# Wide adaLN units, half of a low-half pass on GpSimd, and constant matmuls in TensorE's waits

**Profiler page.** How to read it: one execution, slowest core, us unless ns; L and a number is a source line. 1 busy time by engine, 2 the same in 40 slices (tenths; PEclk the granted TensorE clock), 3 DMA queues, 4 the chain that set the end, 5 groups by cost and what they waited for, 6 DMA issues and landing times.

```text
span 1206.7 us, 20351 instructions
## 1 busy us (share of the span) xinstructions
PE 1146.5 (95%) x7426; PEld 694.5 (58%) x7426; DVE 882.4 (73%) x1376; ACT 591.5 (49%) x1084; POOL 113.1 (9%) x118
## 2 busy tenths in 40 slices
PE   4999999999997999999999999999899998999996
PEld 2545555555544458544444444487555586888885
DVE  4796978879688777778787889647566668655554
ACT  5685575747766424533332322227355454554542
POOL 0003123050601003000000000002000000000000
PEclk8999999999996999999999999999999998999998
DMA  9424240322314243355646456422311214555562
GB/s 386 153 100 140 71 140 35 107 89 78 145 62 183 105 180 135 137 212 189 228 163 230 162 193 240 161 72 76 135 70 70 71 36 140 209 207 191 188 205 80
DMA packets 24535, 174.07 MB, mean 144 GB/s; under 512 B 2720, under 2 KB 2720, under 8 KB 5536
## 3 DMA queue, kind: packets, MB, share of 16 engines
q1 hardware_dynamic: 18432, 128.24, 29.3%
q0 software_dynamic: 4608, 33.56, 7.8%
q10 hardware_dynamic: 1440, 11.53, 2.6%
HBM read 172.27 MB, written 1.05 MB: 144 GB/s over the span
## 4 chain that ended last, share of the span: by engine, by line
PE 84%; DVE 9%; ACT 3%; issue 2%; DMA 1%; SPq 0%; DVEq 0%; ACTq 0%
PE bank L1801 22%; PE bank L1802 22%; PE bank L1803 22%; PE bank L1977 2%; PE bank L2007 2%; PE bank L2018 1%; DVE hl L1065 1%; PE bank L2280 1%; PE bank L1992 1%; PE bank L2294 1%; DVE arena L1460 1%; DVE wl L996 1%; DMA arena<-wada 1%; DVE arena L1463 1%; PE bank L1832 1%
## 5 line engine op out<-in xcount | busy, mean ns | idle before, releaser
L1801 PE MATMUL bank<-hh,wh 128*128 128x512 f16 (+1 forms) x1136 | 384.7, 339 | 6.7 <-DVE hl L1085 2.2
L1802 PE MATMUL bank<-hl,wh 128*128 128x512 f16 (+1 forms) x1136 | 384.1, 338 | 0.0
L1803 PE MATMUL bank<-hh,wl 128*128 128x512 f16 (+1 forms) x1136 | 384.1, 338 | 0.0
L996 DVE SCALAR_TENSOR_TENSOR wl<-raw,wh 128x1024 f16<-128x1024 f32 x220 | 264.8, 1215 | 155.9 <-ACT wh L433 151.6
L433 ACT ACTIVATE wh<-raw 128x1024 f16<-128x1024 f32 x220 | 226.1, 1044 | 260.9 <-PE bank L1803 214.8
L1801 PE MATMUL bank<-arena,wh 128*128 128x256 f16 (+1 forms) x620 | 194.3, 313 | 7.0 <-DVE arena L1516 2.5
L1802 PE MATMUL bank<-arena,wh 128*128 128x256 f16 (+1 forms) x620 | 194.3, 313 | 0.0
L1803 PE MATMUL bank<-arena,wl 128*128 128x256 f16 (+1 forms) x620 | 194.2, 313 | 0.0
L1801 PEld LDWEIGHTS bank<-hh,wh 128*128 128x128 f16 x1136 | 111.8, 98 | 103.4 <-issue 27.2
L1803 PEld LDWEIGHTS bank<-hh,wl 128*128 128x128 f16 x1136 | 111.6, 98 | 86.9
L1802 PEld LDWEIGHTS bank<-hl,wh 128*128 128x128 f16 x1136 | 111.7, 98 | 81.7 <-issue 9.9
(11 more groups left out here) (281 smaller groups left out, 1397.8 us busy)
## 6 DMA issues: line engine op xcount, KB each, us to landing
raw<-wgu SPq DMA_DIRECT2D x44, 1024.0 KB, 4.8
arena<-wadaT POOLq DMA_DIRECT2D x32, 1024.0 KB, 5.0
raw<-wdn SPq DMA_DIRECT2D x16, 896.0 KB, 4.7
raw<-wxg SPq DMA_DIRECT2D x12, 1024.0 KB, 4.9
arena<-wada SPq DMA_DIRECT2D x8, 1024.0 KB, 19.2
raw<-wz SPq DMA_DIRECT2D x8, 1024.0 KB, 4.7
araw<-wada ACTq DMA_DIRECT2D x8, 1024.0 KB, 4.8
raw<-wout SPq DMA_DIRECT2D x8, 1024.0 KB, 5.6
```

What stands on the lines that cost most here:

```text
L996: ve.scalar_tensor_tensor(wl[:, u.slot, a:b], raw[:, u.slot, a:b], WS, wh[:, u.slot, a:b], ALU.mult, ALU.subtract).then_inc(lo_done, 1)
L1801: pe.matmul(o, wh[:, u.slot, wsl], ahi[:, k, a:e], start=st, stop=False)
L1802: pe.matmul(o, wh[:, u.slot, wsl], alo[:, k, a:e], start=False, stop=False)
L1803: i = pe.matmul(o, wl[:, u.slot, wsl], ahi[:, k, a:e], start=False, stop=en)
```

**Timings so far.**

- median of three runs: 1205.1 us (1204.29 to 1206.32)
- profiled execution: its time, its span: 1209.0 us, 1206.7 us
- mean granted TensorE clock: 0.979
- TensorE matmul busy: 1146.5 us, 95%
- VectorE busy: 882.4 us, 73%
- ScalarE busy: 591.5 us, 49%
- GpSimd busy: 113.1 us, 9%
- chain that ended last: PE 84%, DVE 9%, ACT 3%, issue 2%, DMA 1%

**Task.**

```python
# D_MODEL 1024, 256 latent tokens and 256 context tokens, two layers
for i in range(DEPTH):
    sh1, sc1, g1, sh2, sc2, g2 = split(silu(c) @ w_ada[i] + b_ada[i], 6)      # and the same from c_ctx
    a = rmsnorm(x, norm1_w[i]) * (1 + sc1) + sh1
    m = ssd_mixer(a) if i % 2 == 0 else diff_attn(a)
    x = x + g1 * m
    x = x + g2 * swiglu(rmsnorm(x, norm2_w[i]) * (1 + sc2) + sh2)

def ssd_mixer(a):                          # layer 0
    z, xbc, dt = split(a @ w_in)           # 2048, 3072, 64 columns
    y = two chunked scans over conv(xbc)   # forward and backward, four groups of heads
    return rmsnorm(y * silu(z), gnorm_w) @ w_out     # 2048 -> 1024
```

**Change tried.**

- The adaLN units computed by TensorE are stored and loaded in another order: a unit now holds 512 columns for one half of the 1024 input channels, and was 256 columns for all of them. Two units make one output of 512 columns. `ada0` and `ada_part` do four matmuls of 512 columns where they did eight of 256; `ada0_out` evicts 512 columns once where it evicted 256 twice.
- The scan's last pass has four buffers (`n4`) in place of two, and GpSimd does the subtraction of the odd tiles.
- `keep_on0` and `keep_on` multiply constants into banks that are not read: 22, 4, 6 and 6 fp32 matmuls of 256 columns (into 32 rows) in the opening, and 4, 3, 3, 6 and 10 fp16 matmuls of 384 columns at the scan's end. The wait for `e_ok` moves ahead of the sums.

```diff
@@ sync
-            load_first(4)
             load_first(0)
+            load_first(1)
             load(Unit(U_SSD0), wxg[0, :, 0:2048])
             sp.dma_start(dtraw, wdt).then_inc(in_dt, 16)
-            for n in range(1, 4):
-                load_first(4 + n)
+            for n in range(2, ADA_FIRST):
                 load_first(n)
@@ scalar
-            def ada0_out(j):
-
-                act.wait_ge(a0_part, j + 1)
-                act.activation(apart4[:, j, :], GB[2 + j % 2][:, 0:UN], ACT.Copy).then_inc(a0_out, 1)
-
-            ada0_out(0)
+            def ada0_out(p):
+
+                act.wait_ge(a0_part, p + 1)
+                act.activation(apart4[:, p, :], GB[2 + p % 2][:, :], ACT.Copy).then_inc(a0_out, 1)
+
...
-                act.activation(gh[:, k, :], nt[:, k % 2, :], ACT.Copy).then_inc(gn_h, 1)
+                act.activation(gh[:, k, :], n4[k % 4], ACT.Copy).then_inc(gn_h, 1)
@@ vector
             for k in range(17):
                 if k < 16:
-                    if k >= 2:
-                        ve.wait_ge(gn_ok, k - 1)
-                    ve.scalar_tensor_tensor(nt[:, k % 2, :], G[:, k, :], gw[:, k:k + 1], OB[1][:, :], ALU.mult, ALU.mult).then_inc(gn_t, 1)
-                if k:
+                    if k >= 4:
+                        ve.wait_ge(gn_ok if k % 2 == 0 else gn_odd, (k - 4) // 2 + 1)
+                    ve.scalar_tensor_tensor(n4[k % 4], G[:, k, :], gw[:, k:k + 1], OB[1][:, :], ALU.mult, ALU.mult).then_inc(gn_t, 1)
+                if k % 2:
                     ve.wait_ge(gn_h, k)
-                    ve.tensor_tensor(gl[:, k - 1, :], nt[:, (k - 1) % 2, :], gh[:, k - 1, :], ALU.subtract).then_inc(gn_ok, 1)
+                    ve.tensor_tensor(gl[:, k - 1, :], n4[(k - 1) % 4], gh[:, k - 1, :], ALU.subtract).then_inc(gn_ok, 1)
@@ gpsimd
+            for k in range(1, 16, 2):
+                po.wait_ge(gn_h, k + 1)
+                po.tensor_tensor(gl[:, k, :], n4[k % 4], gh[:, k, :], ALU.subtract).then_inc(gn_odd, 1)
             ada_loads(0, ADA_OUT // 2)
@@ tensor
+            def keep_on(n, o):
+
+                for _ in range(n):
+                    pe.matmul(o[:, 0:3 * P].rearrange("p (a l) -> p a l", a=3), masks[:, 2, :], masks[:, :, :], start=True, stop=True)
+
+            def keep_on0(n):
+
+                for _ in range(n):
+                    pe.matmul(GB[0][0:32, 0:256], s2w[:, 0, :], s2w.rearrange("p k b -> p (k b)"), start=True, stop=True)
+
@@ tensor, ada_part
-                for n in range(2):
-                    for q in range(4):
-                        k = 4 * n + q
-                        i = pe.matmul(AB[32 * q:32 * q + 2, b * UN:(b + 1) * UN], s2[:, k, :], araw[:, k * UN:(k + 1) * UN],
-                                      start=(n == 0), stop=(n == 1))
+                for q in range(4):
+                    i = pe.matmul(AB[32 * q:32 * q + 2, :], s2[:, 4 * b + q, :], araw[:, q * 512:(q + 1) * 512],
+                                  start=(b == 0), stop=(b == 1))
@@ tensor, ada0
+                p, h = j // 2, j % 2
+                pe.wait_ge(in_ada[j], 16)
+                if p >= 2 and h == 0:
+                    pe.wait_ge(a0_out, p - 1)
+                for q in range(4):
+                    i = pe.matmul(GB[2 + p % 2][32 * q:32 * q + 32, :], s2w[:, 4 * h + q, :], afirst[:, j, q * 512:(q + 1) * 512],
+                                  start=(h == 0), stop=(h == 1))
+                if h == 1:
+                    i.then_inc(a0_part, 1)
@@ tensor, the opening
             pe.wait_ge(in_kp, 16)
             pe.wait_ge(s2_ok, 2)
+            keep_on0(22)
             ada0(0)
             pe.wait_ge(ssd, KC)
             ssum(0, 0)
             ada0(1)
+            keep_on0(4)
             bcast(0, 0)
             ada0_turn(0)
             ada0(2)
+            keep_on0(6)
             ada0(3)
+            keep_on0(6)
@@ tensor, the scan's end
+            pe.wait_ge(e_ok, 66)
+            keep_on(4, bank[2])
             pe.wait_ge(part_sum, 2)
             for c in range(2):
                 tile_sum(c, sqA[:, 0, c * P:(c + 1) * P], first=(c == 0))
             pe.wait_ge(ssd, SQ_G + 10)
             for c in range(4):
                 tile_sum(c, ssq[:, c * P:(c + 1) * P])
+            keep_on(3, bank[2])
             pe.wait_ge(part_sum, 4)
             tile_sum(2, sqB[:, 0, :])
             pe.wait_ge(gsq, 3)
             for j in range(4):
                 tile_sum(3, sqC[:, j, :])
+            keep_on(3, bank[2])
             pe.wait_ge(pair_sum, 1)
             for c in range(4):
                 i = tile_sum(c, sq[:, 0, c * P:(c + 1) * P], last=True)
             i.then_inc(c_ss, 1)
+            keep_on(6, bank[2])
             bcast(1, 0)
-            pe.wait_ge(e_ok, 66)
+            keep_on(10, bank[2])
...
-                    gemm(Unit(U_OUT + 2 * n + hf), banks, (gh, gl), range(8 * hf, 8 * hf + 8), 0, 15, ready=(gn_ok, 8 * hf))
+                    gemm(Unit(U_OUT + 2 * n + hf), banks, (gh, gl), range(8 * hf, 8 * hf + 8), 0, 15, by_turn=(gn_ok, gn_odd) if n == 0 else None)
```

More of the change, by code:

```diff
@@ L171, in build @@
         s2w = carve(KC * 32).rearrange("p (k b) -> p k b", k=KC)
-        apart4 = araw[:, :].rearrange("p (u f) -> p u f", u=ADA_FIRST)
+        apart4 = araw[:, :].rearrange("p (u f) -> p u f", u=ADA_FIRST // 2)
         at[0] = mark
@@ L315, in build @@
         g_ok, gl_ok, gz_ok, gsq = sem("g_ok"), sem("gl_ok"), sem("gz_ok"), sem("gsq")
-        gn_t, gn_h, gn_ok = sem("gn_t"), sem("gn_h"), sem("gn_ok")
+        gn_t, gn_h, gn_ok, gn_odd = sem("gn_t"), sem("gn_h"), sem("gn_ok"), sem("gn_odd")
+        n4 = (nt[:, 0, :], nt[:, 1, :], n32[:, 0, :], n32[:, 1, :])
         sg_ok, a32_ok, ah_ok, al_ok = sem("sg_ok"), sem("a32_ok"), sem("ah_ok"), sem("al_ok")
@@ L703, in _ @@
             cvt_half(Unit(U_SSD0), 0, 0, UF // 2)
-            ada0_out(1)
+            ada0_out(0)
             cvt_half(Unit(U_SSD0), 1, UF // 2, UF)
@@ L724, in _ @@
                 if k % 2 == 1 and k < KC - 1:
-                    ada0_out(k + 1)
-                    ada0_out(k + 2)
+                    ada0_out(k // 2 + 1)
             cvt(Unit(U_SSD0 + 1))
@@ L1691, in _ @@
             po.memset(pads, 0.0).then_inc(pads_ok, 1)
-            po.wait_ge(a0_part, ADA_FIRST)
+            po.wait_ge(a0_part, ADA_FIRST // 2)
             po.memset(pre[:, 0], 0.0).then_inc(pads_ok, 1)
@@ L1786, in _, with gemm @@
         def _(pe):
-            def gemm(u, outs, acts, ks, first, last, width=UN, hooks=None, t0=0, t1=T, ready=None, also=(), early=None, quiet=False, j0=0, inc=1, second=None):
+            def gemm(u, outs, acts, ks, first, last, width=UN, hooks=None, t0=0, t1=T, ready=None, also=(), early=None, quiet=False, j0=0, inc=1, second=None, by_turn=None):
                 ahi, alo = acts
@@ L1794, in gemm @@
                         pe.wait_ge(ready[0], ready[1] + j + 1)
+                    if by_turn is not None:
+                        pe.wait_ge(by_turn[k % 2], k // 2 + 1)
                     for m, o, a, e in [(m, o, t0, t1) for m, o in outs] + list(also):
@@ L1862, in ada0_turn @@
                     pe.wait_ge(mod_ok, p - 1)
[L1863 to L1867, removed]
+                pe.wait_ge(a0_out, p + 1)
+                for c in range(4):
+                    i = pe.matmul((YB, AB)[p % 2][:, 2 * c:2 * c + 2], apart4[:, p, c * P:(c + 1) * P], sum4, start=True, stop=True)
                 i.then_inc(a0_mm, 1)
@@ L1908, in _ @@
             i.then_inc(dt_mm, 1)
-            pe.wait_ge(a0_out, ADA_FIRST)
+            pe.wait_ge(a0_out, ADA_FIRST // 2)
             gemm(u.plus(1), [(0, GB[2][:, :]), (1, GB[3][:, :])], H, range(KC), 0, KC - 1)
@@ L2369, in _, with halved @@
             norm(N5, 2, SQ_X[5] + KC)
+def halved(w):
+    return w.reshape(2, 4, P, 512).transpose(0, 2, 1, 3).reshape(2, P, UF)
 def packed(w, units):
@@ L2446 @@
         "cols": cols, "keep": keep, "stage": stage, "xT": xT,
-        "wada": packed(a["w_ada"][0], 24)[0:ADA_PE],
+        "wada": np.ascontiguousarray(np.concatenate(
+            [halved(np.concatenate([a["w_ada"][0][:, D + p * UN:D + (p + 1) * UN], a["w_ada"][0][:, p * UN:(p + 1) * UN]], axis=1)) for p in range(4)]
+            + [halved(a["w_ada"][0][:, p * 512:(p + 1) * 512]) for p in range(ADA_FIRST // 2, ADA_PE // 2)])),
         "wadaT": np.concatenate([w.T.reshape(24, 2, P, D).transpose(0, 2, 1, 3) for w in a["w_ada"]])[ADA_PE:48],
```

**Forecast.** It took TensorE's in-order chain to bound the opening, and the sums and broadcast to be on the chain at the scan's end. 1205.1 + 4.5 (opening) - 0.5 (wide units), scan's end about zero: about 1209 us, range 1200 to 1215.

**After the run.** The kernel now needs 0.70% more time.

The kernel after the change took 1214.23 us (median of 6 runs, 1213.18 to 1215.88), the kernel before beside it 1206.01 us (6 runs, 1204.29 to 1208.66). The ratio is 1.0070, 95% interval 1.0059 to 1.0082: slower by 0.7%, some 8 us.

The account below looks back on a forecast made before the run.

Parts of the forecast that it names:

- The strongest way to the other side: Opening and scan's end: fillers fit into the waits, full clock held from 13 us, about 4 us saved in each, 1198 us; faster by over 0.2%: 0.26.
- The price of a filler: Opening: each fp32 constant matmul of 256 columns costs about 0.9 us at half clock, 0.45 at full, one after the other.
- The start of the first product: Opening: the first weight product starts at about 36 us instead of 26, behind the constant matmuls.
- The end of the opening: First weight unit: some 20 us of full-clock work against 25 before, so the opening ends about 4.5 us later.
- The scan's end: Fillers add about 3.2 us to the sums; earlier clock returns about 1.0 and 2.6 us; together about zero.
- The wide units: adaLN units of 512 columns: the same columns in all, a gain of 0.5 us at most.

**Why the prediction was right, and where its sum was off.**

**The cause.** The kernel became some 8 us slower because TensorE works in order, and the constant matmuls put into the opening (the fillers, 38 in fp32) stand ahead of the sums of squares, the broadcast and the first weight product. With all of them taken out the kernel took 1205.07 us, against 1214.23 with them and 1205.46 before the change; the first weight product started at 26.4 us instead of 35.7. The way from that start to the opening's end was the same in both, 43.1 and 43.0 us. The strongest way to the other side, that the fillers fit into the waits, failed on their length: the first 22 took 11.6 us, where TensorE had waited 2.7 us.

**The price of a filler: right.** It was forecast that an fp32 matmul of 256 columns costs 0.45 us at full clock and 0.9 at half, from a broadcast of 512 columns (2.02 us), and not the 0.12 us a record that the adaLN products seem to show, because those run four at once on groups of 32 rows. Measured: records 0.43 us apart at half and 0.21 at full clock, two records a matmul, 22 matmuls in 11.58 us. The Trainium skill, page "FP8 and Floating Point Precision", section "TensorE Precision Notes", says that a true fp32 product makes four passes through the array; the trace agrees, four times 256 columns at 2.4 GHz being 0.43 us. The Trainium skill, page "TensorE: Matmul & The Clock Gate", section "Part 3: Packing small matmuls", says that matmuls on different tiles of the array run concurrently; the trace agrees, with eight adaLN records of 512 columns in 1.0 us at full clock, where one alone would take about 0.43 (an estimate, twice the fillers' 0.21 for 256 columns).

**The start of the first product: right, with some luck.** Forecast about 36 us, measured 35.7. The first 22 fillers ended at 22.0 us and not 23, as the clock rose after 4.3 us of them; the 6 us of the forecast had no row behind them. From there to the product it took 13.6 us, where 13 were forecast, and the two errors partly cancel.

**The end of the opening: too small, twice.** This is the term that was mis-sized. The forecast had "some 20 us of full-clock work" from the first product's start to the end of its weight unit, "against 25 us before". It so credited the change with about 5 us for the full clock, and made 4.5 us of a delay of 10. In the traces that stretch took 25.4 us before and 22.3 after, so 3.1 us came back and not 5. The 20 us of work were right (TensorE was busy for 20.1 us in it), but the sum left out its waits for VectorE's low halves: 1.5 us before, which the 25 us hold, and 2.2 after. The opening of the profiled pair thus became 6.3 us longer. And the half clock was read from one profiled execution, which was not the usual one: its mean clock was 0.979, as in three of nineteen timed runs, and the sixteen others had 0.985 or more. With the opening's fillers out the same stretch took 22.3 us too, at full clock, and that kernel's time equals the time of the kernel before (ratio 0.9998). So the usual run most likely had little or nothing to gain, though no trace of it was kept; measured against the kernel without them, the opening's fillers cost 9.2 us, where 4.5 was forecast.

**The scan's end: right in sum.** Forecast about zero; with the fillers of the scan's end alone taken out the kernel took 1213.72 us, against 1214.23 with them, and the intervals of the ratios to the kernel before overlap (1.0039 to 1.0083 and 1.0059 to 1.0082). Against the kernel before, the sums became 2.6 us longer and the product 2.5 us shorter. By terms the forecast was looser: it left out the six fillers right ahead of the broadcast (1.9 us, of which 1.3 stood idle without them), and the clock gave back 0.7 us of the broadcast and about 1.8 of the product, where 1.0 and 2.6 were forecast. VectorE went at 1.02 us a tile (1.1 forecast, 1.385 before), and the 0.53 us that TensorE had waited for it behind the product was gone.

**The wide units: right.** At most 0.5 us was forecast; the scan's stretch that holds most of them took 295.01 us instead of 295.06, and the kernel with the wide units and GpSimd's tiles alone took 1204.65 us against 1205.10, ratio 0.9994 (0.9983 to 1.0006).

So 1209 us was forecast and 1214.2 measured: on the right side and inside the range of 1200 to 1215, but barely, with a loss twice the one forecast (8.2 us for 4); the term that was mis-sized is what the full clock gives back behind the first product of the opening.

**What to carry to other kernels.**

Work put into an engine's wait is free only if it ends before the wait does: count it in that engine's own order, at the price of its data type and tile position, against the idle time that the trace shows (here 2.7 us between the landing of the constants and that of the first adaLN unit, filled with 11.6). An average per record from a row whose matmuls run side by side is not the price of one alone. And before a gain is taken for a held clock, look at whether the clock falls in the usual run too, and not only in the profiled one.

**What the runs showed of the hardware.**

- The clock of the opening differed from execution to execution. In both profiled executions of the kernel before it was half from 24 to 34 us, behind a short wait of TensorE for an adaLN unit (1.2 and 1.4 us). Two kernels of this case have the same opening without fillers: in the one it stayed at 1.00 behind a wait of 0.95 us for that unit, in the other, behind 1.27 us, it was half from 24 us to about 27 only.
- At the scan's end thirty matmuls of one column kept TensorE busy by the profile for 6.5 us, and the granted clock stayed at 0.50 through them and the broadcast behind (the stretch of 13.4 us). With the fillers among them the clock rose after 386 us, about 12 us after the first filler; in the opening, where the fillers stand back to back, it rose 4.3 us after the first.
- GpSimd's subtraction of a 128x512 tile took 1.16 us. VectorE's multiplications beside it took 0.74 us, no longer than before (0.75). VectorE's own subtractions (0.69 us, as before) never ran beside GpSimd's: they lie between them (one of VectorE's from 390.87 to 391.56 us, GpSimd's from 389.54 to 390.69 and from 391.58), so these runs do not show what the two cost each other.
